# Cache copies of the first stage of a hybrid decoder layer: eleven among the weight pieces up to piece 13, none behind piece 7, one in place of four behind the k rows

## Chip, cores and metric

One core of one Trainium2 chip. The metric is the device time of one execution in microseconds, as the median of several runs. TensorE does matmuls and transposes, VectorE (DVE) and ScalarE (ACT) do elementwise work and move results out of PSUM, GpSimd (POOL) does little in this stage, SyncE (SP) issues almost all DMAs.

## The reference, cut to what matters

One decoder layer is run for a prompt (1024 tokens) and for a sample batch (8 sequences of 4 new tokens, 32 rows). The first stage of the kernel computes, for all 1056 rows:

```python
u = x * (1 + sc1) + sh1
proj = u @ w_in                    # 1024 -> 2560 columns
xa, ga, q, k, v = jnp.split(proj, ...)
y_a, new_conv, h_last = rglru_branch(xa, ga, ...)   # conv, two gates, scan, gelu
q, k = rope(q), rope(k)
```

Among the outputs are the sliding caches of the sample batch. They are the old caches shifted by the four new tokens:

```python
k_all = jnp.concatenate([k_buf, k], axis=1)     # (8, 2048 + 4, 8, 64)
new_k, new_v = k_all[:, -2048:], v_all[:, -2048:]
```

So for each of the 8 sequences, 2044 rows of 512 floats have to be copied from the input cache to the output cache, for k and for v: 16 copies of 4088 KB (4.19 MB) each, from DRAM to DRAM. Nothing in the kernel computes with the copied rows of the output. Behind this stage come attention, the sample batch's attention, output projection and layer norm, routing, the experts and a last normalisation.

## The kernel before, in words

The stage is the function `front`. The projection weight `w_in` (1024 x 2560) comes in 20 pieces of 512 KB. Pieces 0 to 7 are 128 columns wide, over all 1024 input rows, and serve the recurrent group in the order X0, G0, X1, G1, X2, G2, X3, G3 (`BLOCKS`). Pieces 8 to 11 are the four quarters (over the input rows) of the 512 v columns, 12 to 15 those of k, 16 to 19 those of q.

A piece lands in `n_wr`, which has two slots (`RAW = 2`). ACT makes its upper part `n_wh` (`upper(n)`, L648), DVE the rest `n_wl` (`lower(n)`, L830). Both have six slots. The loader of piece n waits on SP until `lower(n - 2)` is done (L364), then issues at L373. `copy_cache(n)` (L375 to L377) issues one whole cache copy without any wait; copies 0 to 7 are the k cache, 8 to 15 the v cache. Loads and copies are issued by the same engine, SP, so they all go to one hardware queue. The semaphore of the copies, `s_cache`, is waited for only at the very end of the kernel (L2793), for 12 copies. The other four copies are issued in the attention stage (L1084).

SP's program after the first loads, and before the change:

```python
copied = 0
for n in range(RAW, NPIECE):
    load_piece(n)
    if n in COPIES:
        copy_cache(copied)
        copied += 1
sp.wait_ge(s_qt.sem, s_qt.at(NTT))
for _ in range(LAST):
    copy_cache(copied)
    copied += 1
sp.wait_ge(s_tr.sem, s_tr.at(1))
```

Behind that SP issues eleven small stores of the conv and hidden states (L429 to L432) and waits until they have landed (L433). The nine turned k row tiles are what `s_qt.at(NTT)` stands for. At the end of the stage all engines meet (`all_engine_barrier`, whose instructions show as L130), and only then does attention begin: SP issues the mask `bias` (L1079) and the first conditioning weights (L1092), TensorE computes the first scores (L1130).

The order of work on the compute engines is written out by hand. TensorE runs the events X0, G0, X1, r0, i0, G1, X2, r1, i1, G2, X3, r2, i2, G3, where an X or G is a projection block of 72 matmuls (L502) and r and i are the gates of one channel group (L531). An event e uses one of two groups of PSUM banks and waits until event e - 2 has been moved out. `squares(c)` (L540) sums squares of a group's output. Then come nine products of v rows (L566 to L568), each of which needs pieces 8 to 11, with `squares(2)` behind the second, then those of k and of q with their transposes (L582).

ACT's program for the groups, in order: move X of the next group out (`evict_x`, L676), the end of the group before (`ends`, L721), the two gates' tanh (L693), the decays (L697 to L702), `upper(n)`, the square root (L713), move G out (L683, L684), gelu (L688), then `upper(n+1)` and `upper(n+2)`. For the third group, `upper(10)` and `upper(11)` stand together ahead of the square root. Thus `upper(5)` and `upper(6)` stand ahead of `evict_x(2)`, `upper(8)` and `upper(9)` ahead of `evict_x(3)`, and `upper(11)` ahead of the third group's root. DVE has the convolution (L866 to L881), `lower` (L830), `decay` (L891), the gelu argument (L887) and the scan (L898 to L910), also in a fixed order.

Of the kernel before, what the change touches and what calls it, by code (L numbers as in the profile page):

```python
# [135 lines left out]
def program(nc, a, out, dram):  # L136
    ctx = ExitStack()
    with ctx:
# [13 lines left out]
        with ExitStack() as late:  # L152
            sbl = alloc(late)
            at_a = aligned(nc.sbuf_base)
            gelu_in = sbl("gelu_in", [P, CT, TOK])
            ssq = sbl("ssq", [P, NT + 1, CT])
            with ExitStack() as c2:
                sb2 = alloc(c2)
                at_q = aligned(nc.sbuf_base)
                qT = sb2("qT", [P, PAIRS, TOK])  # L160
                kT = sb2("kT", [P, PAIRS, TOK])
                at_v = aligned(nc.sbuf_base)
                v = sb2("v", [P, NT + 1, DB])
                front(nc, a, out, dram, ident, cols, silu, gelu_in, ssq, qT, kT, v, at_q, at_v, s_cache)
                at_b = aligned(nc.sbuf_base)
                ybT = sb2("ybT", [P, PAIRS, TOK])
                at_r = aligned(nc.sbuf_base)
                ring0 = {"at": at_r, "slots": sb2("ring0", [P, 4, 4, DB]),
                         "at_far": aligned(nc.sbuf_base), "far": sb2("ring_far", [P, 4, 4, DB]),
                         "wo": nc.alloc_sbuf_tensor_at("wo_early", [P, 4, D], F32, offset=at_r + 2 * 16 * DB)}  # L170
                attention(nc, a, out, dram, ident, silu, qT, kT, v, ybT, ring0, s_ring0)
                split = {n: nc.alloc_sbuf_tensor_at(n, [P, CT, TOK], F32R, offset=at)
                         for n, at in (("yah", at_q), ("ybh", at_q + 4 * CT * TOK), ("yal", at_a), ("ybl", at_b))}
                sampling(nc, a, ident, qT, kT, v, gelu_in, ybT, ssq, at_v, split, ring0, s_ring0, s_wo)
                mixing(nc, a, out, dram, ident, cols, gelu_in, ybT, ssq, logits, at_v, split, ring0, s_wo, s_rows)
# [28 lines left out]
def front(nc, a, out, dram, ident, cols, silu, ga, ssq, qT, kT, v_all, at_q, at_v, s_cache):  # L204
# [6 lines left out]
    NTAIL = B * TS + (CONVW - 1) + 1 + B  # L211
    TAIL_S, TAIL_P, TAIL_HP, TAIL_HS = 0, NS, NS + 3, NS + 4
    NTT = NT + 1
    COPIES = (2, 3, 4, 5, 7, 8, 10, 11)
    LAST = 4
    HALF = MW // 2
    ROT = 2
    EVENTS = ["X0", "G0", "X1", "r0", "i0", "G1", "X2", "r1", "i1", "G2", "X3", "r2", "i2", "G3", "r3", "i3"]
# [5 lines left out]
    with ExitStack() as ctx:  # L224
# [119 lines left out]
        def _(sp):  # L344
# [17 lines left out]
            def load_piece(n):  # L362
                if n >= RAW:
                    sp.wait_ge(s_wl.sem, s_wl.at(n - RAW + 1))  # L364
                if n < len(BLOCKS):
                    c, g = int(BLOCKS[n][1]), BLOCKS[n][0] == "G"
                    src = w_in[:, :, g * DA + c * P:g * DA + (c + 1) * P]
                else:
                    section, i = divmod(n - len(BLOCKS), 4)
                    col = 2 * DA + SECTIONS[section] * DB  # L370
                    src = w_in[:, 2 * i:2 * i + 2, col:col + DB]
                dst = wr[:, n % RAW, :].rearrange("p (k m) -> p k m", k=src.shape[1])
                sp.dma_start(dst, src).then_inc(s_wr[n % RAW].sem, s_wr[n % RAW].unit)  # L373

            def copy_cache(n):  # L375
                b, (src, dst) = n % B, ((kc, ko), (vc, vo))[n // B]
                sp.dma_start(dst[b:b + 1, 0:PAST - TS, :], src[b:b + 1, TS:PAST, :]).then_inc(s_cache.sem, s_cache.unit)  # L377
# [39 lines left out]
            copied = 0  # L417
            for n in range(RAW, NPIECE):
                load_piece(n)
                if n in COPIES:  # L420
                    copy_cache(copied)
                    copied += 1
            sp.wait_ge(s_qt.sem, s_qt.at(NTT))
            for _ in range(LAST):
                copy_cache(copied)
# [2550 lines left out]
```

## Time and profile before

| | |
|---|---|
| median of 3 runs | 1351.03 us (1347.67 to 1355.89) |
| the profiled execution | 1351.48 us |
| its span in the trace | 1349.7 us |
| TensorE matmul, busy | 1195.8 us (89%) |
| VectorE, busy | 737.3 us (55%) |
| ScalarE, busy | 577.8 us (43%) |
| GpSimd, busy | 137.9 us (10%) |
| data moved by DMA | 316.94 MB, 235 GB/s over the span |

The span is from the first to the last instruction of the profiled execution; 1.8 us of its time lie around the span. The first stage takes the first 340 us of it. Busy shares are averages over stages with different limits.

### The profile page before, as it was taken

What the parts mean: (1) busy time and instruction counts of PE and PEld (TensorE: products, weight loads), DVE (VectorE), ACT (ScalarE), POOL (GpSimd) and SP (SyncE); (2) the same over time, 40 slices, a digit from 0 to 9 for tenths busy, and PEclk for the clock granted to TensorE, in tenths of its full rate; (3) what the DMA queues carried; (4) which work ended last, traced back from release to release, by engine and by line L of the source; (5) the groups of instructions that cost most, each with busy time, mean ns of one, the idle gap of its engine ahead of it and who ended that gap; (6) DMA issues with size and microseconds to landing.
All of it is one profiled execution on the core that took longest, in us unless ns stands there. A gap on an engine that the chain in (4) does not pass through costs nothing. (4 is left out here: it accounts for less than half of the span.)

```text
span 1349.7 us, 20901 instructions
## 1 busy us (share of the span) xinstructions
PE 1195.8 (89%) x6933; PEld 904.1 (67%) x6934; DVE 737.3 (55%) x1247; ACT 577.8 (43%) x845; POOL 137.9 (10%) x129
## 2 busy tenths in 40 slices
PE   5999899998799979879993499999999999999854
PEld 3799777876355558437872377778778877778621
DVE  3457524343456747536545685799631455476147
ACT  3655532110355644222333165678531455465124
POOL 0000000000000000002431200011000000000055
PEclk8899989999899999969996699999999999999977
DMA  9998911269769938975325585999561455596194
GB/s 335 362 313 280 333 66 58 78 204 312 270 219 373 328 110 274 312 220 166 136 98 199 180 328 212 370 381 387 219 226 48 169 202 216 208 381 254 39 347 178
DMA packets 102028, 316.94 MB, mean 235 GB/s; under 512 B 12845, under 2 KB 21533, under 8 KB 95290
## 3 DMA queue, kind: packets, MB, share of 16 engines
q1 hardware_dynamic: 85146, 273.97, 57.9%
q0 software_dynamic: 6432, 23.33, 4.8%
q10 hardware_dynamic: 10384, 18.76, 3.7%
q8 instruction: 41, 0.67, 0.2%
q14 instruction: 25, 0.20, 0.1%
HBM read 281.22 MB, written 101.93 MB: 284 GB/s over the span
## 5 line engine op out<-in xcount | busy, mean ns | idle before, releaser
L2605 DVE TENSOR_TENSOR e_downl<-e_wd,e_downh 128x1024 fp32r<-128x1024 f32 x64 | 74.1, 1219 | 66.4 <-ACT e_downh L2500 66.4
L2667 PE MATMUL e_psY<-e_downh,e_hTh 128*128 128x512 f32 x216 | 91.0, 421 | 16.1 <-DVE e_hTl L2626 14.5
L2500 ACT CAST e_downh<-e_wd 128x1024 fp32r<-128x1024 f32 x64 | 62.4, 1046 | 69.1 <-DMA e_wd<-in_w_exp_down 69.1
L566 PE MATMUL n_psA<-n_wh,u_h 128*128 128x512 f32 (+1 forms) x216 | 88.4, 409 | 0.4 <-DVE n_wl L830 0.4
L2667 PE MATMUL e_psG<-e_uph,e_xTh 128*128 128x512 f32 x216 | 88.4, 409 | 0.2 <-issue 0.2
L2667 PE MATMUL e_psG<-e_gateh,e_xTh 128*128 128x512 f32 x216 | 86.5, 400 | 0.5 <-DVE e_gatel L2599 0.5
L568 PE MATMUL n_psA<-n_wh,u_l 128*128 128x512 f32 (+1 forms) x216 | 86.1, 399 | 0.0
L2668 PE MATMUL e_psG<-e_gateh,e_xTl 128*128 128x512 f32 x216 | 86.0, 398 | 0.0
L2668 PE MATMUL e_psG<-e_uph,e_xTl 128*128 128x512 f32 x216 | 86.0, 398 | 0.0
L2669 PE MATMUL e_psG<-e_gatel,e_xTh 128*128 128x512 f32 x216 | 85.9, 398 | 0.0
L567 PE MATMUL n_psA<-n_wl,u_h 128*128 128x512 f32 (+1 forms) x216 | 85.8, 397 | 0.0
L2669 PE MATMUL e_psG<-e_upl,e_xTh 128*128 128x512 f32 x216 | 85.8, 397 | 0.0
L2668 PE MATMUL e_psY<-e_downh,e_hTl 128*128 128x512 f32 x216 | 85.7, 397 | 0.0
L2669 PE MATMUL e_psY<-e_downl,e_hTh 128*128 128x512 f32 x216 | 85.6, 396 | 0.0
L2599 DVE TENSOR_TENSOR e_gatel<-e_wg,e_gateh 128x1024 fp32r<-128x1024 f32 x64 | 74.1, 1219 | 16.4 <-ACT e_gateh L2493 16.4
L2505 ACT CAST e_xTh<-e_psT 128x512 fp32r<-128x512 f32 x56 | 32.7, 584 | 108.5 <-PE e_psT L2662 101.9
L2599 DVE TENSOR_TENSOR e_upl<-e_wu,e_uph 128x1024 fp32r<-128x1024 f32 x64 | 74.0, 1217 | 0.0
L2493 ACT CAST e_gateh<-e_wg 128x1024 fp32r<-128x1024 f32 x64 | 62.3, 1046 | 12.6 <-issue 12.6
L2493 ACT CAST e_uph<-e_wu 128x1024 fp32r<-128x1024 f32 x64 | 62.3, 1049 | 4.7 <-DMA e_wu<-in_w_exp_up 4.7
L2610 DVE TENSOR_TENSOR e_xTl<-e_psT,e_xTh 128x512 fp32r<-128x512 f32 x56 | 38.6, 689 | 46.9 <-ACT e_xTh L2505 46.9
L2667 PEld LDWEIGHTS e_psY<-e_downh,e_hTh 128*128 128x128 f32 x216 | 41.0, 190 | 26.6 <-DVE e_downl L2605 14.3
L2573 POOL COPY e_ids<-ids 128x1 int32 (+1 forms) x28 | 15.3, 548 | 415.5 <-PE e_psT L2662 411.2
(412 smaller groups left out, 2602.7 us busy)
## 6 DMA issues: line engine op xcount, KB each, us to landing
e_wg<-in_w_exp_gate SPq DMA_DIRECT2D x16, 2048.0 KB
e_wu<-in_w_exp_up SPq DMA_DIRECT2D x16, 2048.0 KB
e_wd<-in_w_exp_down SPq DMA_DIRECT2D x16, 2048.0 KB, 14.9
out_k_s<-in_cache_win_k SPq DMA_DIRECT2D x8, 4088.0 KB, 25.0
out_v_s<-in_cache_win_v SPq DMA_DIRECT2D x8, 4088.0 KB, 35.0
a_wring<-in_w_ada SPq DMA_DIRECT2D x16, 1024.0 KB, 5.0
scratch_y<-e_y ACTq DMA_DIRECT2D x54, 256.0 KB, 4.4
n_wr<-in_w_in SPq DMA_DIRECT2D x20, 512.0 KB, 10.6
```

Of the source, the lines that this page charges most:

```text
L566: nc.tensor.matmul(dst, lh, rh, start=(k == 0), stop=False)
L567: nc.tensor.matmul(dst, lh, rl, start=False, stop=False)
L568: last = nc.tensor.matmul(dst, ll, rh, start=False, stop=(k == KD - 1))
L2493: nc.scalar.copy(w[name][H_][:, k:k + 2, :], ew[name][:, k:k + 2, :]).then_inc(s_wh.sem, s_wh.unit)
L2500: nc.scalar.copy(w["down"][H_][:, k, :], ew["down"][:, k, :]).then_inc(s_dh.sem, s_dh.unit)
L2505: nc.scalar.copy(xT[H_][:, par, 4 * half:4 * half + 4, :], psT[:, :, :]).then_inc(s_xh.sem, s_xh.unit)
L2599: nc.vector.tensor_tensor(w[name][L_][:, 2 * i:2 * i + 2, :], ew[name][:, 2 * i:2 * i + 2, :], w[name][H_][:, 2 * i:2 * i + 2, :], ALU.sub ...
L2605: nc.vector.tensor_tensor(w["down"][L_][:, k, :], ew["down"][:, k, :], w["down"][H_][:, k, :], ALU.subtract).then_inc(s_dl.sem, s_dl.unit)
L2610: nc.vector.tensor_tensor(xT[L_][:, par, blocks, :], psT[:, :, :], xT[H_][:, par, blocks, :], ALU.subtract).then_inc(s_tc.sem, s_tc.unit)
L2667: nc.tensor.matmul(dst, left[H_], right[H_], start=first, stop=False)
L2668: nc.tensor.matmul(dst, left[L_], right[H_], start=False, stop=False)
L2669: return nc.tensor.matmul(dst, left[H_], right[L_], start=False, stop=last)
```

## The change

`COPIES` becomes a table that says how many cache copies are issued behind a piece. Before, one copy stood behind each of the pieces 2, 3, 4, 5, 7, 8, 10 and 11, and four behind the wait for the k rows. Now one stands behind each of 2, 3, 4, 6, 8, 9, 10, 11 and 13, two behind piece 5, none behind piece 7, and one behind the wait for the k rows. The total stays 12. No other instruction is changed.

```diff
-    COPIES = (2, 3, 4, 5, 7, 8, 10, 11)
-    LAST = 4
+    COPIES = {2: 1, 3: 1, 4: 1, 5: 2, 6: 1, 8: 1, 9: 1, 10: 1, 11: 1, 13: 1}
+    LAST = 1
...
             for n in range(RAW, NPIECE):
                 load_piece(n)
-                if n in COPIES:
+                for _ in range(COPIES.get(n, 0)):
                     copy_cache(copied)
                     copied += 1
```

## Rows read from the trace of the kernel before

**Rows 1.** The page: the DMA engines' busy share in 40 slices of 33.7 us.
```profile
DMA  9998911269769938975325585999561455596194
```

**Rows 2.** Waits of SP from 284 to 345 us: total, times, longest.
```profile
SPq L224 <- DMA out_h_s<-st_rows: 48.9, 1, 48.9
```

**Rows 3.** Timeline, 326 to 352 us: start, duration, engine, line, operation.
```profile
334.58 0.27 ACT L745 COPY qT<-n_psQ 128x128 f32<-128x128 f32 x1 [1.68 <-PE n_psQ L582]
...
340.65 1.65 PE L1130 MATMUL a_psS<-kT,qT 64*128 64x128 f32 x8 [6.11 <-PEq L130]
```

**Rows 4.** Timeline of ACT, 30 to 345 us.
```profile
103.85 1.05 ACT L648 CAST n_wh<-n_wr 128x1024 fp32r<-128x1024 f32 x1 [3.87 <-DMA n_wr<-in_w_in]
106.22 1.04 ACT L676 COPY xa<-n_psA 128x1056 f32<-128x1056 f32 x1 [1.32 <-PE n_psA L502]
...
140.35 1.04 ACT L648 CAST n_wh<-n_wr 128x1024 fp32r<-128x1024 f32 x1 [11.93 <-DMA n_wr<-in_w_in]
...
155.56 1.05 ACT L648 CAST n_wh<-n_wr 128x1024 fp32r<-128x1024 f32 x1 [5.03 <-DMA n_wr<-in_w_in]
```

**Rows 5.** Timeline of PE, 0 to 345 us and 134 to 222 us.
```profile
107.79 1.94 PE L531 MATMUL n_psA<-xc,wx 128*128 128x352 f32 x6
...
142.39 2.53 PE L531 MATMUL n_psA<-xc,wx 128*128 128x352 f32 x6 [4.00 <-ACT xa L676]
...
173.41 2.77 PE L540 MATMUL n_psQ<-one_col,sq 128*128 128x1 f32 x18 [2.56 <-ACT sq L721]
```

**Rows 6.** Timeline of DVE: the rests of pieces 5 and 6, and of 11.
```profile
106.68 2.35 DVE L830 TENSOR_TENSOR n_wl<-n_wr,n_wh 128x1024 fp32r<-128x1024 f32 x2
...
156.65 1.23 DVE L830 TENSOR_TENSOR n_wl<-n_wr,n_wh 128x1024 fp32r<-128x1024 f32 x1 [4.86 <-ACT n_wh L648]
```

**Rows 7.** Line L373, piece 5, then piece 6: issue, then time to landing.
```profile
L373 SPq DMA_DIRECT2D n_wr<-in_w_in x1: 4497/4497/4497, 65.4 to 65.4; - x1
DMA to landing us min/median/max: 25.4/25.4/25.4
...
L373 SPq DMA_DIRECT2D n_wr<-in_w_in x1: 368/368/368, 89.7 to 89.7; - x1
DMA to landing us min/median/max: 14.1/14.1/14.1
```

**Rows 8.** Line L377, the copy behind piece 5: issue, then time to landing.
```profile
L377 SPq DMA_DIRECT2D out_k_s<-in_cache_win_k x1: 14260/14260/14260, 69.9 to 69.9; - x1
DMA to landing us min/median/max: 32.3/32.3/32.3
```

**Rows 9.** Copy behind piece 10 (L377), piece 11 (L373), copy behind it (L377).
```profile
L377 SPq DMA_DIRECT2D out_k_s<-in_cache_win_k x1: 517/517/517, 135.2 to 135.2; - x1
DMA to landing us min/median/max: 17.9/17.9/17.9
...
L373 SPq DMA_DIRECT2D n_wr<-in_w_in x1: 367/367/367, 142.7 to 142.7; - x1
DMA to landing us min/median/max: 12.9/12.9/12.9
...
L377 SPq DMA_DIRECT2D out_k_s<-in_cache_win_k x1: 517/517/517, 143.1 to 143.1; - x1
DMA to landing us min/median/max: 24.3/24.3/24.3
```

**Rows 10.** Line L377, the four copies behind the k rows, together.
```profile
L377 SPq DMA_DIRECT2D out_v_s<-in_cache_win_v x4: 523/592/598, 284.1 to 285.9; - x4
DMA to landing us min/median/max: 14.9/35.0/53.0
```

**Rows 11.** Windows: stretch, length, busy of five engines, PEclk, DMA share, GB/s.
```profile
10.00:20.00 10.00, 8.32 (x74) 6.08 (x72) 4.15 (x6) 3.52 (x6) 0.00 (x0) 1.00 1.03 399
...
47.00:90.00 43.00, 42.14 (x259) 39.45 (x254) 24.26 (x49) 27.09 (x27) 0.00 (x0) 1.00 1.00 348
...
111.00:169.00 58.00, 54.00 (x298) 50.06 (x297) 34.32 (x43) 29.95 (x30) 0.00 (x0) 0.94 0.96 336
```

## The prediction

> **What bounds the stage now.** I read the page's DMA slices first. In the first stage (slices 1 to 10) the DMA engines are full for the first five slices, nearly idle in the sixth to eighth (168 to 270 us), and full again in the tenth [rows 1]. The change moves three of four late copies into the early full stretch. So I look at who waits for a DMA at each end.
>
> At the late end the waits of SP show one long wait, 48.9 us, for the last small store [rows 2]: the small stores were issued behind the four late copies, whose last lands at 285.9 + 53.0 = 338.9 us [rows 10]. ACT, the last of the compute engines, is through at 334.58 + 0.27 = 334.85, yet the next stage begins at 340.65 [rows 3]. SP, not the compute, ends this stage.
>
> At the early end ACT's timeline shows where a late weight piece hurts. ACT waited 3.87 us for piece 6 (landed at 103.8), 11.93 us for piece 9 and 5.03 us for piece 11 [rows 4]. Of these only the wait for piece 9 stopped TensorE at once: 4.00 us ahead of the second gate of group 2, because `evict_x(3)` stands behind `upper(9)` on ACT [rows 5]. The wait for piece 11 reached TensorE later: `lower(11)` at 156.65 stands ahead of the decay, the root and the scan of group 2, and `squares(2)` at 173.41 waited 2.56 us for their result [rows 5, 6].
>
> **The queue.** Every landing in this stretch fits one line of transfers served in order. Piece 5 landed at 65.4 + 25.4 = 90.8, the copy behind it at 69.9 + 32.3 = 102.2, piece 6, issued while that copy was under way, at 89.7 + 14.1 = 103.8 [rows 7, 8]. The copy behind piece 10 landed at 153.1, piece 11 at 155.6, its copy at 167.4 [rows 9]. So a copy behind a piece costs 11.4 to 11.8 us, and a piece behind a copy 1.6 to 2.5 us. I take 11.6 for a copy and 1.8 for a piece, nearer the lower of the two rows. A check by bytes comes below: the stretch from 47 to 90 us moved 348 GB/s at a full share [rows 11].
>
> **Part 1: the fifth copy, behind piece 5.** It is issued right after the fourth, and piece 6 after it. Piece 6 now lands at 102.2 + 11.6 + 1.8 = 115.6 instead of 103.8. SP may be held in the issue (the fourth copy's issue took 14.26 us [rows 8]), but even a second such hold would end at about 98, well before the queue reaches piece 6, so it costs nothing; it would if it went past 114. The cast of piece 6 ends at 116.7 and `evict_x(2)`, 106.2 before, at about 117.7. The second gate of group 1 on TensorE, at 107.79 before [rows 5], needs those banks and starts at about 118: a new stall of some 10 us.
>
> **Part 2: the copies behind pieces 6, 8 and 9, none behind 7.** The queue has no gap any more. From 102.2 on it carries copy, piece 6, copy, 7, 8, copy, 9, copy, 10, copy, 11: five copies and six pieces. Each load is issued before the queue reaches it: piece 7 needs `lower(5)`, which ends near 108 as before [rows 6], piece 8 `lower(6)`, now right behind piece 6's cast, near 118; piece 9 `lower(7)`, and pieces 10 and 11 the two behind group 1's scan, all of them about 10 to 15 us later than before and each about 10 us ahead of its turn in the queue. Piece 9 comes up at 102.2 + 3 x 11.6 + 4 x 1.8 = 144.2, only some 4 us later than before, while TensorE's block X3 is late by 10: `evict_x(3)` is no longer what TensorE waits for. So the old 4.00 us stall goes; TensorE is about 6 to 7 us late at G3. The slow clock that follows a stall (the stalled gate took 2.53 us against 1.94 [rows 5]) moves with the stall, and I count it at zero.
>
> **Part 3: piece 11 decides.** 102.2 + 5 x 11.6 + 6 x 1.8 = 171.0 against 155.6: **15.4 us later**. By bytes: 5 x 4.19 + 6 x 0.52 = 24.1 MB at 348 GB/s is 69.2 us, which gives 171.4. ACT and DVE will be waiting for it (piece 9 is past them since 145, piece 10 since 158). From `lower(11)` to `squares(2)` there is a serial chain of 173.41 - 156.65 = 16.8 us [rows 5, 6] that none of the moved work shortens. TensorE can do the two first v products meanwhile, but `squares(2)` stands behind the second. So it is 15.4 us late there, and its wait there grows from 2.56 to some 10 us. This takes in the 6 to 7 us of part 2; they are not added.
>
> **Part 4: the copies behind 11 and 13.** The queue then holds a copy, pieces 12, 13 and the last early copy: all landed by about 171 + 2 x 11.6 + 2 x 1.8 = 198. Those pieces serve the k rows, behind nine v products, and the queue was nearly idle until 270 without anyone being held up by it [rows 1]. Cost nothing: the v products cover them.
>
> **Part 5: one late copy instead of four.** The k rows' wait ended at 284.1 at the latest [rows 10] and now ends at about 299.5; one copy takes at most the 14.9 us of the first of the four [rows 10], the small stores follow, and SP is at the barrier before 320. The compute engines, at 334.85 + 15.4 = 350.3, are now last. What lies behind the last of them (before: from the last landing to the first scores, 340.65 - 338.9 = 1.75 us, small stores included) stays. So the credit is 340.65 - 334.85 - 1.8 = **4.0 us**. That is all this part can give. Less idle might leave TensorE's clock higher at the start of attention; bounds 0 to -1.5 us, I take 0, since the wait for the mask remains.
>
> **Sum.** +15.4 - 4.0 = +11.4 us. Nothing later absorbs it: the barrier starts everything behind it anew, and `s_cache` is waited for at the very end only. The profiled execution took 1351.48 us, 0.45 above the median, so its 1362.9 stands for a median of about 1362.4.
>
> The bounds of a copy inside a full queue: 11.4 (lowest row) gives +10.4; (53.0 - 14.9 + 1.8) / 3 = 13.3, from the four late ones [rows 10], gives +19.9. With the rate of the later stretch, 336 GB/s [rows 11], +14.3.
>
> **Rival A, a faster queue: no change.** When the queue is filled ahead without gaps it might run as in the fastest window seen, 399 GB/s [rows 11]. Then piece 11 lands at 102.2 + 60.4 = 162.6, 7.0 late, and the sum is +3.0: 1354.0. Its point of decision is the landing of piece 11: at 159.6 the change breaks even, under 166.3 it is within 0.5%. Against it: that window is of loads into SBUF, and the only full window with copies has 348. The Trainium skill, "DMA: Bandwidth & Descriptors", section Specifications, puts the fabric's ceiling at 435 GB/s; by it, as an estimate, the 24.1 MB would take 55.4 us and the change would bring -2.0 us. The trace does not come near it with copies. Chance 0.20, other small mishaps of my timing included.
>
> **Rival B, pieces do not wait behind copies: faster.** If a piece could be served beside copies, nothing of part 1 to 3 would come and the 4.0 us would stay, and a better place of the copies might take the old stalls of 4.00 and 2.56 us too: 1340 to 1347. It decides on piece 6: landed before 106 it is this rival. For it: 14.1 us for piece 6 could partly be its own time. Against it: 25.4 us for piece 5 with two copies ahead [rows 7]. The same page, section Queues, rings and completion order, says that completion is not in order per issuing engine, though one ring's descriptors are taken in order. By it an overtaking would be possible only where transfers use different engines; the landings above show none. Chance 0.08.
>
> **Rival C, worse: a copy at 13.3 us,** as among the four late ones, where copies stand back to back as now do the fourth and fifth: 1371. Chance 0.12, on the same side.
>
> **Chances.** My forecast 0.60, A 0.20, B 0.08, C 0.12. 0.5% is 6.8 us, about what a measurement of this kernel can tell from no change. Of B half is over it; of my forecast some 0.04 falls within it. So faster 0.04, same 0.20 + 0.04 + 0.04 = 0.28, slower 0.68. The range reaches from near A to near C: 1353 to 1371.
>
> **What would show it.** In the trace of the changed kernel: piece 6 landing at 114 to 117; TensorE waiting 9 to 11 us for ACT L676 near 108, and not at 138; ACT waiting over 10 us for piece 11 and its cast at 169 to 173; `squares(2)` near 189; SP's wait at L224 ending before 320; TensorE's wait at L130 about 2 us instead of 6.11; first scores at 350 to 353. If piece 11 lands before 160, or the first scores start before 345, I am wrong.

## The result and the profile after

The changed kernel's median is 1364.70 us (five runs, 1361.05 to 1371.66), beside 1351.03 us for the kernel before. The medians lie 13.7 us apart; the ratio is 1.0111 with a 95% interval of 1.0077 to 1.0145, so 10 to 20 us slower. The forecast was 1362.4 us, slower. A second timing of the same kernel (run 1) gave 1.0101 (1.0070 to 1.0131).

The first profile of the changed kernel is its slowest run of the five (1371.66 us, span 1369.9). Its page shows the DMA engines busy one slice longer than in [rows 1], and nearly idle in slices 9 and 10, where [rows 1] has the late copies:

```profile
DMA  9999971221669948877333587899661355597185
```

ACT's timeline answers to [rows 4]: the casts of pieces 6, 7, 9, 10 and 11, and the evict that stands behind piece 6.

```profile
116.02 1.04 ACT L648 CAST n_wh<-n_wr 128x1024 fp32r<-128x1024 f32 x1 [16.25 <-DMA n_wr<-in_w_in]
116.97 1.03 ACT L676 COPY xa<-n_psA 128x1056 f32<-128x1056 f32 x1
...
129.43 1.05 ACT L648 CAST n_wh<-n_wr 128x1024 fp32r<-128x1024 f32 x1 [2.81 <-DMA n_wr<-in_w_in]
...
143.74 1.05 ACT L648 CAST n_wh<-n_wr 128x1024 fp32r<-128x1024 f32 x1 [4.26 <-DMA n_wr<-in_w_in]
...
157.78 1.05 ACT L648 CAST n_wh<-n_wr 128x1024 fp32r<-128x1024 f32 x1 [0.30 <-DMA n_wr<-in_w_in]
...
171.57 1.05 ACT L648 CAST n_wh<-n_wr 128x1024 fp32r<-128x1024 f32 x1 [12.75 <-DMA n_wr<-in_w_in]
```

Piece 6 is 12.2 us later, piece 9 only 3.4, piece 11 16.0. TensorE's gates and sums of squares answer to [rows 5]:

```profile
118.06 3.89 PE L531 MATMUL n_psA<-xc,wx 128*128 128x352 f32 x6 [10.31 <-ACT xa L676]
...
150.85 1.94 PE L531 MATMUL n_psA<-xc,wx 128*128 128x352 f32 x6
...
189.41 3.77 PE L540 MATMUL n_psQ<-one_col,sq 128*128 128x1 f32 x18 [8.25 <-ACT sq L721]
```

The stall of 10.3 us ahead of the second gate of group 1 is new, the one of 4.00 us near 138 is gone, and `squares(2)` comes 16.0 us later, its wait grown from 2.56 to 8.25 us. At the end of the stage SP's waits answer to [rows 2], and SP's timeline and TensorE's waits to [rows 3]:

```profile
SPq L224 <- PEq L224: 33.8, 1, 33.8
...
SPq L224 <- DMA out_h_s<-st_rows: 12.3, 1, 12.3
```

```profile
352.83 0.37 SPq L1079 DMA_DIRECT2D bias<-in_k_bias  x1
```

```profile
PE a_psS L1130 <- PEq L130: 1.5, 1, 1.5
```

SP waited 12.3 us for its small stores instead of 48.9, then 33.8 us for the others. The mask is issued at 352.83, before at 340.61, though ACT is through at 351.63, 1.20 us ahead of the mask, where in the kernel before it was through at 334.85, 5.76 us ahead.

The windows between the barriers (here the first stage, attention and the sample batch), columns as in [rows 11], show where the rest of this profile's time lies:

```profile
0.00:351.90 351.90, 312.59 (x1637) 255.75 (x1638) 149.18 (x243) 121.67 (x140) 2.07 (x11) 0.93 0.65 225
351.90:513.70 161.80, 143.91 (x1216) 84.54 (x1216) 93.92 (x354) 80.05 (x208) 1.45 (x3) 0.94 0.76 260
513.70:615.50 101.80, 85.49 (x1034) 55.23 (x1034) 49.84 (x71) 29.55 (x35) 4.46 (x5) 0.85 0.83 250
```

12.2 us of the 20.2 us between the two profiles are in the first stage. The sample batch's stage took 101.8 us; in the profile of before it took about 97. That difference needed runs of its own.

### The profile page after: what moved, and what is told of

The parts are those of the page before. It is cut to its first block and busy times, and to the rows that moved or that the text cites. A ratio compares the mean times of both kernels' runs of the same rounds, so it can differ in the third digit from the quotient of the medians.

```text
span 1369.9 us, 20901 instructions
## 1 busy us (share of the span) xinstructions
PE 1201.9 (88%) x6933; PEld 907.5 (66%) x6934; DVE 738.9 (54%) x1247; ACT 578.0 (42%) x845; POOL 138.1 (10%) x129
## 5 line engine op out<-in xcount | busy, mean ns | idle before, releaser
L2667 PE MATMUL e_psY<-e_downh,e_hTh 128*128 128x512 f32 x216 | 91.0, 421 | 16.3 <-DVE e_hTl L2626 14.7
L2505 ACT CAST e_xTh<-e_psT 128x512 fp32r<-128x512 f32 x56 | 32.7, 584 | 109.0 <-PE e_psT L2662 102.4
## 6 DMA issues: line engine op xcount, KB each, us to landing
n_wr<-in_w_in SPq DMA_DIRECT2D x20, 512.0 KB, 12.7
```

The costliest lines, as they stand in the source:

```text
L2505: nc.scalar.copy(xT[H_][:, par, 4 * half:4 * half + 4, :], psT[:, :, :]).then_inc(s_xh.sem, s_xh.unit)
L2667: nc.tensor.matmul(dst, left[H_], right[H_], start=first, stop=False)
```

## The experiments

Two theories. **T1**: the landing of piece 11 sets when `squares(2)` can come, hence the stage; the late end gives a credit of 4 us. **T2**: the new stall near 108 us is the loss. Further rivals stand in the expectations. A code edit is always to the table of copies, unless shown. Landings below are read by ACT's cast of the piece, where ACT waited for it.

**1. The changed kernel again (after_again).** No edit.

> The changed kernel once more, unaltered. Theory T1 (piece 11's landing decides in the first stage, less a credit at its end, and nothing else changes): the first stage ends 12 us later than before (mask issue at 352 to 353.5 against 340.6), while attention (158 us) and the sample batch's stage (97 us) take what they took before; total 1361 to 1365. Rival T3 (the changed order of copies also slows later stages): attention takes about 161 us again and the sample batch's stage about 102, as in the first profile of the changed kernel, total 1369 to 1372 in this profile too.

Measured: 1361.96 us, mask issue at 350.17, 1.8 us under the range that T1 gave. Attention took 157 us (158 before), but the sample batch's stage 102.4 us, as in the first profile. Neither theory is whole: T1 is right on attention and the total and 2 us off on the first stage, T3 is right on the third stage.

**2. The fifth copy back behind piece 7 (fifth_behind_7).**

```diff
-    COPIES = {2: 1, 3: 1, 4: 1, 5: 2, 6: 1, 8: 1, 9: 1, 10: 1, 11: 1, 13: 1}
+    COPIES = {2: 1, 3: 1, 4: 1, 5: 1, 6: 1, 7: 1, 8: 1, 9: 1, 10: 1, 11: 1, 13: 1}
```

> The changed kernel, but the second copy behind piece 5 goes back behind piece 7. The number of copies ahead of piece 11 stays nine. T1: piece 6 lands near 104 and the TensorE stall near 108 (10.3 us) is gone, a stall of 7 to 9 us comes back near 138 (piece 9 at 144), piece 11 still lands at 170 to 173, and the stage ends within 1.5 us of the changed kernel's: 12 us over before. Rival T2 (the new stall ahead of the second gate of group 1 is what costs the time): the stage ends 6 to 10 us earlier than the changed kernel's, 2 to 6 us over before.

Measured: 1363.26 us, ratio 1.0107 (1.0077 to 1.0137). PE's timeline:

```profile
106.85 1.94 PE L531 MATMUL n_psA<-xc,wx 128*128 128x352 f32 x6
...
145.21 3.81 PE L531 MATMUL n_psA<-xc,wx 128*128 128x352 f32 x6 [9.29 <-ACT xa L676]
...
189.77 3.77 PE L540 MATMUL n_psQ<-one_col,sq 128*128 128x1 f32 x18 [5.87 <-ACT sq L721]
```

The stall near 108 is gone, one of 9.3 us stands near 136, and `squares(2)` comes 0.4 us behind that of the changed kernel's first profile and 2.9 us behind its third. Mask issue 352.43, where T2 had 6 to 10 us earlier than the changed kernel. This exchanged one stall for another of like length, so it speaks against T2 only as far as the place of the stall goes. Run 3 decides.

**3. The stall kept, piece 11 made early (light_p11).**

```diff
-    COPIES = {2: 1, 3: 1, 4: 1, 5: 2, 6: 1, 8: 1, 9: 1, 10: 1, 11: 1, 13: 1}
+    COPIES = {2: 1, 3: 1, 4: 1, 5: 2, 6: 1, 8: 1, 11: 1, 13: 3}
```

> The changed kernel with two copies behind piece 5, but those behind pieces 9 and 10 moved behind 13 (three there). The stall near 108 stays as it is (10 us). T1: piece 11 lands near 153, squares(2) comes 3 to 5 us later than before instead of 15, the end credit of 4 us stays, the stage ends at 339 to 342: total 1349 to 1352, 12 us under the changed kernel. T2: the stall stays, so the stage ends near 350 and the total is 1360 or more.

Measured: 1348.66 us, ratio 1.0000 (0.9977 to 1.0023). PE's timeline:

```profile
116.47 3.89 PE L531 MATMUL n_psA<-xc,wx 128*128 128x352 f32 x6 [8.72 <-ACT xa L676]
...
176.72 2.10 PE L540 MATMUL n_psQ<-one_col,sq 128*128 128x1 f32 x18 [0.25 <-ACT sq L721]
```

With the stall of 8.7 us in full (8.7 and 9.0 us in the changed kernel's second and third profile) the stage is done at 337.82. Two copies taken from ahead of piece 11 gave back 13 us of the changed kernel's total. T2, which had 350 and 1360 or more, falls. T1 has the size right; the stage ended 1.2 us and the total 0.3 us under its ranges.

**4. Only the late copies moved (late_to_13).** The kernel before with `13: 3` and `LAST = 1`.

> The kernel before, with three of the four late copies moved behind piece 13, where the queue is idle, and nothing added ahead of piece 11. T1: landings up to piece 13 as before, pieces 14 and 15 land near 208, ahead of their use near 217; SP's wait for the small stores ends before 305 and the stage ends 4.0 us earlier (mask issue near 336.6); total 1347. Rival: the three copies hold up pieces 14 and 15 beyond 217 or the compute engines' own end takes longer than 334.9, and the gain is under 1 us.

Measured: 1342.33 us, ratio 0.9957 (0.9935 to 0.9980), faster than both kernels. The mask issue at 330.69 was 9.9 us earlier than in the one profile of before, more than twice what T1 had, and the total 5 us under its 1347. That called for the next two runs.

**5. The kernel before again (before_again).** No edit.

> The kernel before, unaltered, for a second profile beside the others. Two first profiles left two questions. (1) Late copies moved behind piece 13 ended the first stage 9.9 us earlier than the one profile of before, where T1 had 4.0. If part of that is the spread between executions, this profile's stage ends near 336 to 338 (mask issue), not 340.6. (2) The sample batch's stage took 101.5 to 102.4 us in the two profiles of the changed kernel against 96.9 to 97.9 in three others. T1 says chance: this profile may show either. T3 says the changed kernel does it: 97 us here.

Measured: 1347.69 us, mask issue at 339.28, sample batch 97.8 us. The spread between two profiles of this stage is 1.3 us, too little for point (1).

**6. Three late copies left out (drop3).** The kernel before with `LAST = 1` and the final wait for 9 copies instead of 12; three copies of the v cache are not made.

> The kernel before with one late copy instead of four and nothing in their place: three v cache copies are left out. It isolates the end of the stage. T1: everything up to 284 us as before, SP's wait ends before 306, the stage ends 4.0 us earlier than in before_again, and the total is 4 us under before; late_to_13 (same, with the three copies behind piece 13) equals it within 2 us. Rival T4 (the late copies also slow the q products, or the copies in the early stretch matter to something else than landing order): this gains 6 us or more, or late_to_13 differs from it by more than 2 us.

Measured: 1344.36 us, ratio 0.9974 (0.9957 to 0.9992), so 1 to 6 us faster; mask issue at 332.27, 7.0 us earlier than in before_again, 1.6 us from late_to_13. Its credit at the end: in before_again ACT was through at 334.26, 5.02 us ahead of the mask issue, here at 331.08, 1.19 ahead; 3.8 us, as T1 had it. The other 3.2 us come between `squares(2)` (172.82 and 172.65) and ACT's end. T1's 4 us hold for the total (4.0 us under before), not for the mask issue, where rival T4 had 6 us or more. T4's reason, that the late copies slow the q products, is not borne out: from `squares(2)` to ACT's end it took 161.4 us in before_again with four late copies, but also 162.1 in spread and 161.4 to 162.6 in three profiles of the changed kernel with one, and 158.4 here. What sets these apart is TensorE's clock. Windows of 2 us, first those of before, then those of drop3 (third column from the right: TensorE's granted clock):

```profile
170.00:172.00 2.00, 0.84 (x4) 0.36 (x2) 1.83 (x6) 0.00 (x0) 0.00 (x0) 1.00 0.03 11
172.00:174.00 2.00, 0.59 (x6) 0.59 (x6) 0.24 (x1) 1.73 (x4) 0.00 (x0) 1.00 0.00 0
174.00:176.00 2.00, 2.00 (x15) 1.99 (x14) 0.43 (x1) 1.53 (x3) 0.00 (x0) 0.63 0.35 131
176.00:178.00 2.00, 2.00 (x7) 1.60 (x8) 1.92 (x2) 0.48 (x1) 0.00 (x0) 0.50 0.13 9
178.00:180.00 2.00, 2.00 (x6) 1.61 (x5) 0.00 (x0) 0.00 (x0) 0.00 (x0) 0.50 0.83 264
180.00:182.00 2.00, 2.00 (x7) 1.53 (x7) 0.00 (x0) 0.00 (x0) 0.00 (x0) 0.66 0.67 249
```

```profile
172.00:174.00 2.00, 1.86 (x15) 1.42 (x14) 0.00 (x0) 1.54 (x5) 0.00 (x0) 1.00 0.00 0
174.00:176.00 2.00, 2.00 (x14) 1.75 (x14) 1.20 (x2) 1.73 (x2) 0.00 (x0) 1.00 0.35 131
176.00:178.00 2.00, 2.00 (x10) 1.64 (x9) 1.17 (x2) 0.00 (x0) 0.00 (x0) 1.00 0.31 53
```

Where TensorE waited 2.56 us ahead of `squares(2)` (1.85 us in before_again), its clock went to the lower level (1.2 GHz) for 6.9 us. In drop3 it waited 0.14 us there and the clock stayed at the upper level. Whether TensorE waits is a matter of a microsecond or two: in drop3 its second v product ended at 172.51, in the two profiles of before at 170.85 and 170.97, since its clock had been at the lower level for longer by then, 6.9 us around the stall near 138 and 3.5 us from 159.8 on, against 3.5 us in all in before and 6.9 us in before_again. So part of the 9.9 us of late_to_13 is such luck, and its ratio is the better measure.

**7. The copies on GpSimd's queue (pool_queue).** SP's calls of `copy_cache` are gone; in GpSimd's program:

```diff
+            for n in range(RAW, NPIECE):
+                pool.wait_ge(s_wl.sem, s_wl.at(n - RAW + 1))
+                for _ in range(COPIES.get(n, 0)):
+                    pool.dma_start(...)
```

> The changed kernel with its twelve copies issued by GpSimd on its own queue, each behind the same piece's wait as before (the last behind the k rows); the weight pieces stay on SP's queue. T1 holds that the order within one queue makes the pieces late: with two queues a piece shares the engines with a copy but is not behind it, so it lands within 4 to 8 us of its issue; the stall near 108 shrinks to under 3 us, piece 11 lands before 156, the stage ends near 337, total 1345 to 1350. Rival T5 (the pieces are late because the DMA engines or the memory are full, whatever the queue): pieces take 10 us or more and the total stays over 1357.

Measured: 1393.38 us, ratio 1.0329 (1.0292 to 1.0365). By their numbers this run is T5's, and T1 as I put it here, that two queues would spare the pieces, fails. Line L373 of this run, three pieces: piece 7, issued 31 us behind the last copy, piece 9, with a copy issued 10 us before it and another 0.3 us behind it, and piece 5, with three copies issued within 1.3 us of it:

```profile
L373 SPq DMA_DIRECT2D n_wr<-in_w_in x1: 367/367/367, 140.1 to 140.1; - x1
DMA to landing us min/median/max: 4.0/4.0/4.0
...
L373 SPq DMA_DIRECT2D n_wr<-in_w_in x1: 367/367/367, 152.2 to 152.2; - x1
DMA to landing us min/median/max: 20.6/20.6/20.6
...
L373 SPq DMA_DIRECT2D n_wr<-in_w_in x1: 367/367/367, 83.4 to 83.4; - x1
DMA to landing us min/median/max: 54.3/54.3/54.3
```

A queue of its own made such a piece worse off. The nearest pair is piece 9 of the changed kernel, with a copy issued 9 us before it and another 0.4 us behind it, all on SP's queue: it landed in 11.9 us, 1.3 us behind the first of the two copies. Here it took 20.6 us and landed 1.7 us behind the second, at 172.8. Piece 5 landed at 137.7, 1.2 us behind the last of four copies, and piece 11 (28.5 us) at 203.7, 0.8 us behind the last of two. On one queue a piece waits for the copies ahead of it; on two it also waited for those issued behind it. The line of piece 9 in the changed kernel:

```profile
L373 SPq DMA_DIRECT2D n_wr<-in_w_in x1: 368/368/368, 131.8 to 131.8; - x1
DMA to landing us min/median/max: 11.9/11.9/11.9
```

The Trainium skill, "DMA: Bandwidth & Descriptors", section Queues, rings and completion order, says an engine takes turns between queues by packets. The packets in the trace agree with turns, since neither queue was shut out: from 98 to 111 us the 16 engines moved 64 packets of the copies, 65,408 bytes and some 2.5 us each, and 80 of piece 5, 512 bytes each. With about one packet for one, the piece's 0.5 MB could not get done until the copies were. Pieces 8 and later have packets of 2,048 bytes; from 159 to 171 us 147 of them went beside 48 of the copies. Why it was about one for one there and three for one here is not known. The run also let two copies start near 32 us, among loads that they stood behind before, so its total is not the price of the queue alone. T1's link itself held: piece 11 was cast at 203.73 and `squares(2)` came at 221.58.

**8. Piece 9 early too (spread).** `{2: 1, 3: 1, 4: 1, 5: 1, 7: 1, 10: 1, 13: 3, 15: 2}`, `LAST = 1`.

> Copies behind 2, 3, 4, 5, 7 and 10 (one each), three behind 13, two behind 15, one behind the k rows: two fewer than before ahead of piece 11, none right ahead of pieces 9 and 10. T1: piece 9 lands near 130, so the 4 us stall near 138 is gone as well as the one of 2.6 us before squares(2); with the end credit the stage ends 8 to 11 us earlier than in before_again; total 1338 to 1342. Rival: VectorE's or ScalarE's own order holds TensorE in the same places and only the credit of 4 us shows, total near 1345.

Measured: 1343.69 us, ratio 0.9965 (0.9944 to 0.9986), mask issue at 331.78. Both are short of what T1 had (1338 to 1342, and 8 to 11 us at the mask issue, measured 7.5). The table has one copy fewer ahead of piece 11 than before (six instead of seven), not two as the expectation says. The stall near 138 is gone, but ACT waited for piece 11 and TensorE for `squares(2)`:

```profile
150.64 1.05 ACT L648 CAST n_wh<-n_wr 128x1024 fp32r<-128x1024 f32 x1 [7.11 <-DMA n_wr<-in_w_in]
```

```profile
168.50 3.77 PE L540 MATMUL n_psQ<-one_col,sq 128*128 128x1 f32 x18 [5.74 <-ACT sq L721]
```

In the profiled execution, of 1346.99 us, the sample batch's stage took 102.6 us; how long it took in the others is not known.

**9. The copy behind piece 10 away as well (two_fewer_more).** `{2: 1, 3: 1, 4: 1, 5: 1, 7: 1, 13: 3, 15: 2, 17: 1}`, `LAST = 1`.

> The run called spread with its copy behind piece 10 moved back too: one copy behind each of 2, 3, 4, 5 and 7, three behind 13, two behind 15, one behind 17, one behind the k rows. In spread the stall near 138 was gone but ScalarE waited 7.1 us for piece 11 and TensorE 5.7 us ahead of squares(2), after which its clock was at half for some 6 us. T1 (piece 11 sets the end of the chain to squares(2)): piece 11 now lands before 146, squares(2) comes at 161 to 164 without a stall, the clock stays full, the stage's mask issue is at 322 to 326, total 1332 to 1337. Rival T6 (the chain of group 2 on ScalarE and VectorE is the floor by itself): TensorE still waits 3 us or more ahead of squares(2), mask issue at 329 to 332, total 1340 or more.

Measured: 1335.57 us, ratio 0.9919 (0.9890 to 0.9948). `squares(2)` at 163.33 after a wait of 0.25 us: T6 falls by its numbers, though that wait was for ACT, so the chain of group 2 was only just in time. The mask issue at 326.54 is 0.5 us over the range given, for a reason in DVE's waits from 200 to 300 us:

```profile
DVE n_rot L933 <- DMA out_k_p<-n_rot: 7.2, 1, 7.2
```

**10. One copy of the change alone (only_5).** The kernel before with two copies behind piece 5 and none behind 7.

> The kernel before with one copy moved: two behind piece 5, none behind 7; the four late copies stay. Ahead of piece 11 stand seven copies, as before. T1: the stall near 108 is there in full (9 to 10 us), piece 9 is no longer late, the queue has a gap while piece 7 waits for its turn, piece 11 lands at 158 to 162, squares(2) comes 3 to 6 us later than before, and since SP's four late copies also start later, the stage ends 3 to 7 us later: total 1351 to 1355. T2 (the stall near 108 is the loss): the stage ends 9 us or more later, total 1357 or more.

Measured: 1360.03 us, ratio 1.0096 (1.0060 to 1.0131); mask issue at 349.03, 9.7 us over before_again. By its stated numbers this is T2's. The trace has T1's link all the same: piece 11 was cast at 163.01, `squares(2)` came at 180.85. What failed is my estimate of the landing. Behind the stall, pieces 10 and 11 were issued later (145.7 and 146.8, before 134.8 and 142.7), each with a copy, so piece 11 stood behind a copy that had only just been issued. And there is no credit here: ACT was through at 342.79, the mask was issued 6.2 us later, after the four late copies.

**11. The changed kernel a third time (after_third).**

> The changed kernel a third time, for its profile alone. The first stage: mask issue at 350 to 353. The sample batch's stage has taken 101.6 and 102.4 us in the two profiles of this kernel, and 96.9 to 98.3 in all others but two (100.1 and 102.6). If the changed order causes it (T3): 101 to 103 again. If it is chance: 97 to 98 would show that.

Measured: one run of 1363.86 us, mask issue at 350.74, and the sample batch's stage took 97.2 us. T3 falls as a rule. Attention took 159.7 us in this profile and 161.4 and 157.2 us in the two others of this kernel, so the later stages vary by some microseconds of their own.

**12. The copy behind piece 17 behind the k rows (no_17).** As run 9 without `17: 1`, `LAST = 2`.

> The run called two_fewer_more with its copy behind piece 17 moved behind the k rows (two there). In that run VectorE waited 7.2 us near 236 for the store of a k row tile, issued by ScalarE while two copies were under way, and TensorE 3.4 us for VectorE; from squares(2) to the end of the stage it took 162.0 us where runs without a stall took 158.3. T7 (the copy behind 17 holds up the store): both waits go, squares(2) stays at 163, the mask issue comes at 322.5 to 324.5 instead of 326.5, total 1331 to 1335. Rival: pieces 16 and 17, which land after the copies behind 15, hold the stage, and the mask issue stays at 326 or later.

Measured: 1335.61 us, ratio 0.9912 (0.9883 to 0.9941). Both waits are gone and from `squares(2)` to ACT's end it took 158.25 us (run 9: 162.00), so T7 holds on the waits. But `squares(2)` came at 166.26, 2.9 us later than in run 9, in work that the edit does not touch: TensorE did not wait there, but its clock was at the lower level for 3.5 us from 123.2 and from 153.9 on, which it never was in run 9 up to that point. The mask issue at 325.71 misses the range, and the totals of the two cannot be told apart.

The runs in one table, in us, sorted by the cast of piece 11. In the last four something else set `squares(2)`: in light_p11, two_fewer_more and no_17 piece 11 was there before ACT came to it, and in late_to_13 TensorE's own work ended last.

| run | cast of piece 11 | squares(2) | difference | mask issue |
|---|---|---|---|---|
| spread | 150.64 | 168.50 | 17.86 | 331.78 |
| drop3 | 154.80 | 172.65 | 17.85 | 332.27 |
| before_again | 154.97 | 172.82 | 17.85 | 339.28 |
| before | 155.56 | 173.41 | 17.85 | 340.61 |
| only_5 | 163.01 | 180.85 | 17.84 | 349.03 |
| after_third | 169.06 | 186.90 | 17.84 | 350.74 |
| after_again | 169.78 | 187.62 | 17.84 | 350.17 |
| after | 171.57 | 189.41 | 17.84 | 352.83 |
| fifth_behind_7 | 171.94 | 189.77 | 17.83 | 352.43 |
| pool_queue | 203.73 | 221.58 | 17.85 | 384.26 |
| two_fewer_more | 143.77 | 163.33 | | 326.54 |
| no_17 | 145.52 | 166.26 | | 325.71 |
| late_to_13 | 153.15 | 171.24 | | 330.69 |
| light_p11 | 157.16 | 176.72 | | 337.82 |

## Why the prediction was right

**Part 1** had the cast of piece 6 from 115.6 and a stall of some 10 us; measured 116.02 and 10.31. SP was held for 14.6 us in the issue of the fourth copy, 0.6 in that of the fifth and 13.0 in that behind piece 6, at no cost, as argued. **Part 2** had piece 9 at 144.2 and the old stall gone; measured 143.74 and gone (it was 4.00 us in the one profile read, 6.2 us in before_again). **Part 3** had piece 11 at 171.0, 15.4 us late; in three profiles it was at 171.57, 169.78 and 169.06, so 13.8 to 16.3 us later than the mean of two of before (155.3). From the landing of the fourth copy to that of piece 11 it took 69.5 us in the first profile and 69.1 in the third, against 68.8 predicted. That it is so close is partly luck: in the third the five copies took 11.2 to 12.7 us each, 59.3 in all where the sum had 58.0, and the six pieces 1.3 to 2.0 us each, 9.8 in all where it had 10.8. The serial chain behind piece 11 is what the table shows: 17.83 to 17.86 us from cast to `squares(2)` in ten runs with casts 53 us apart. Run 3, with the stall kept and the loss gone, shows that this, and not the stall, is the term that counts; TensorE's wait there was 6.7 to 8.3 us, not some 10. **Part 4** cost nothing, as said. **Part 5** had a credit of 4.0 us; measured 340.61 - 334.85 = 5.76 before and 352.83 - 351.63 = 1.20 after, so 4.6 us against the first profile of before and 3.8 us against the second.

Sum of the first stage: predicted +11.4 us; the mask issue moved by 351.2 (mean of three) - 339.9 (mean of two) = **+11.3 us**. What the prediction did not have: "nothing later absorbs it" was right, yet the medians differ by 13.5 to 13.7 us in both timings. The 2 us or so over the stage's 11.3 were not found in one place. That the forecast total of 1362.4 falls as near as it does to 1364.70 and 1361.96 owes something to chance: the five executions of the changed kernel alone lie 10.6 us apart. The sample batch's stage took 101.8, 102.4 and 97.2 us in three profiles of the changed kernel and 96.9 and 97.8 in two of before; whether it is slow more often after the change stays open, with profiles this few (the last section has what the slow ones share).

The clock term, "counted at zero", came out near zero, but not because the slow clock moved with the stall: the changed kernel has more of it. The windows from 90 to 200 us, columns as in [rows 11], of before and of the changed kernel's first profile:

```profile
90.00:200.00 110.00, 103.44 (x533) 92.39 (x533) 55.63 (x77) 53.75 (x58) 0.00 (x0) 0.94 0.67 234
```

```profile
90.00:200.00 110.00, 89.74 (x461) 81.09 (x460) 54.23 (x76) 45.62 (x49) 0.00 (x0) 0.86 0.98 341
```

Most of the additional slow stretches lie ahead of `squares(2)`, where TensorE had 6.7 to 8.3 us to wait anyway and so lost nothing by them. The slow stretch behind `squares(2)` is in the kernel before as well, so it nearly cancels: from `squares(2)` to ACT's end it took 161.4 us in both profiles of before and 162.2, 161.4 and 162.6 in three of the changed kernel. Against a kernel without that slow stretch it is worth some 3 us: 158.4 and 158.3 in drop3 and late_to_13.

**Rival A** (piece 11 under 166.3) and **rival C** (near 179) did not come. **Rival B** was wrong in its mechanism too: run 7 shows that beside copies on another queue a piece lands later than behind them on one.

## What to carry to other kernels

A bulk transfer that nobody waits for still has a price, set by the next load behind it that somebody does wait for. So find the loads that start a chain of dependent work, and put the bulk behind them in the queue, not ahead. Here piece 11 was such a load. Three late copies moved right behind piece 13, into the idle stretch, made the kernel 0.4% faster than before, and with no copy behind pieces 8 to 12 it was 0.8 to 0.9% faster; two more copies ahead of piece 11 made it 1.1% slower. The size of a stall is not its price. In run 3 one of 8.7 us came in place of an old one (6.2 us in before_again) and a wait of 1.85 us ahead of `squares(2)`, and made `squares(2)` 3.9 us later than in before_again. In run 10 one of the same size made it 8.0 us later, because it also delayed the issue of later loads.

## What the runs showed of the hardware

- A load of 512 KB on another queue than the bulk copies is not sheltered from them. With no copy under way it took 4.0 us, and 3.7 us with one issued 0.5 us behind it (pieces 7 and 13 of pool_queue). With copies of 4.19 MB beside it, it landed 0.8 to 1.7 us behind the last of them, also of those issued after it: 20.6, 28.5 and 54.3 us (pieces 9, 11 and 5). On one queue with the copies, a load issued right behind one or more of them landed 1.2 to 3.2 us behind the last of those ahead of it, whatever was issued after. The other queue here was GpSimd's, which the profile lists as software_dynamic; ScalarE's was not tried with copies.
- TensorE's clock went to the lower level for 6.9 us at `squares(2)`, a string of 18 one-column matmuls, after a wait of 2.56 us (before) and 1.85 us (before_again). The wait alone does not decide: with 0.14 and 0.25 us of it in drop3 and two_fewer_more the clock stayed at the upper level, but with 0.25 us in light_p11 it fell for 3.5 us, and behind `squares(1)` with no wait at all it fell for 3.5 us in drop3, late_to_13 and no_17. The rule behind it stays open. Windows of light_p11, whose `squares(2)` ran from 176.72 to 178.82:

```profile
178.00:180.00 2.00, 2.00 (x13) 1.77 (x14) 1.12 (x1) 1.80 (x2) 0.00 (x0) 1.00 0.87 305
180.00:182.00 2.00, 2.00 (x7) 1.56 (x6) 1.24 (x2) 0.00 (x0) 0.00 (x0) 0.56 0.79 271
182.00:184.00 2.00, 2.00 (x7) 1.57 (x6) 0.00 (x0) 0.00 (x0) 0.00 (x0) 0.59 1.46 471
```

- In all five profiles in which the sample batch's stage took over 100 us (the changed kernel's first two, fifth_behind_7, only_5, spread) TensorE stopped for 1.1 to 2.5 us in the midst of one string of matmuls (L1464), waiting for nothing that the profile shows; in eight others the longest such stop was 0.5 us. In pool_queue there was a stop of 1.2 us too, yet the stage took 98.5 us, so a stop does not always come with a slow stage. Its cause is open. The changed kernel's first profile, PE's timeline; its third profile has the 32 matmuls in one piece of 1.08 us:

```profile
547.46 0.63 PE L1464 MATMUL s_psS<-s_kTs,s_qz 128*32 128x128 f32 x13 [0.97 <-DVE s_mn L1619]
549.37 1.42 PE L1464 MATMUL s_psS<-s_kTs,s_qz 128*32 128x128 f32 x19 [1.27 <-issue]
```

```profile
543.54 1.08 PE L1464 MATMUL s_psS<-s_kTs,s_qz 128*32 128x128 f32 x32 [0.97 <-DVE s_mn L1619]
```
